# The output projection of the first block moved into the layers' stage, with its gate loads and norms rearranged

## The chip, the cores and the metric

One Trainium2 chip, one of its cores. The metric is the device time of one execution in microseconds (us), the median of three runs. In the profile PE is TensorE, PEld its weight loads, DVE VectorE, ACT ScalarE, POOL GpSimd and SP SyncE, whose DMA queue is SPq.

## What is computed

Two blocks of a network with model width D = 2048 run over 512 tokens. The first block ends with a projection and a gated residual, the second has two layers that begin with a norm of the residual stream:

```python
def hybrid_layer(...):
    ...
        return rms_norm(y.astype(dtype) @ w_out, post_w)

    h_lat = h_lat + gate_l[:, None] * merge(ssd_l, gdn_l, z_l, h_lat.dtype)
...
    for l in range(DEPTH_2):
        h = rmsnorm(x, norm_g[l])
        proj = h @ w_in[l]
        ...
        y = jnp.concatenate([y_a, y_d, y_m], axis=-1) @ w_out[l]
        x = x + y
```

The gate is a third part of silu(c) @ w_ada + b_ada, 2048 values. So between y and the first layer product stand a 2048 x 2048 product, a norm over the result, the gate times it added to x, and a norm over the new x.

## The kernel before

All tensors lie transposed, 16 blocks of 128 features by 512 tokens (KT = 16, LAT = 512). Full precision comes from splitting: a value is rounded to a short format (hi, ScalarE) and the remainder is taken (lo, VectorE), and each product is three matmuls: hi with hi, lo with hi, hi with lo. The program is a row of phases; each phase has one instruction stream per engine, the engines meet at a barrier between phases, and every engine takes its stream strictly in order, waiting on semaphores.

Phase "out" is `project_out`. Its `Stream` brings w_out in 16 loads of 1 MB through two slots on SyncE (L464), ScalarE rounds them (L473), VectorE takes remainders (L479), TensorE multiplies, two output blocks of 128 features at a time over all 16 input blocks (L498, 768 matmuls). y comes in four loads (L2063), is rounded at L2132 and its remainder taken at L2180. After each pair of blocks ScalarE copies the result to `res` (L2123) and squares it (L2126), and TensorE adds the squares over features with a matrix of ones (`add_squares`, L2097). GpSimd loads the gate's part of w_ada in 32 loads of 512 KB into two slots `wg` (L2080), VectorE accumulates them in `gacc` (`add_gate`, L2167 and L2170, 64 steps), and TensorE turns the sum into columns (`turn_gate`, L2103). Behind the last product: the norm (L2196, L2142, L2198), `res` times it (L2202 on VectorE and L2083 on GpSimd by turns), gate and residual into x (L2206), squares of x (L2147), their sums (L2116), a second norm (L2209, L2149, L2211), and x is stored as x1T (L2072).

Phase "lay" is `layers`. Its weights come in units of 512 KB, 8 input blocks for one output block, through a ring of four slots on SyncE (L2394), 144 units a layer. Round a unit (`split`, L2619 on ScalarE, L2778 on VectorE), three units ahead of TensorE (LEAD = 3). A unit's 24 matmuls are at L2482. Between units every engine does what tables by beat (`norm_at`, `score_at`, `turn_at`) assign to it. The layer's input u is made block by block from x and its norm `x_rs` through four slots `four` (`make_u`, L2899 and L2903; ScalarE rounds it at L2727). The first four units go in pairs so that each block of u serves two output blocks. In "lay" the head is

```python
for k in range(0, 4 * LEAD, 4):
    make_u(0, range(k, k + 4))
    split(k // 4)
```

Of the kernel before, what the change touches and what calls it, by code (L numbers as in the profile page):

```python
# [432 lines left out]


class Stream:

    def __init__(self, ph, ctx=True, banks=True, uk=KT // 2, deep=2, slots=2):
        self.UK, self.U, self.deep, self.slots = uk, KT // uk, deep, slots
        self.stage = ph.sb("stage", [P, deep, uk, 256])
        self.whi = ph.sb("whi", [P, slots, uk, 256], F32R)
        self.wlo = ph.sb("wlo", [P, slots, uk, 256], F32R)
        self.w_loaded = [ph.sem(f"w_loaded{j}") for j in range(deep)]  # L450
        self.hi_ready, self.lo_ready = ph.sem("hi_ready"), ph.sem("lo_ready")
        self.unit_done, self.bank_free = ph.sem("unit_done"), ph.sem("bank_free")
        self.lat = [[ph.pb(f"lat{s}{m}") for m in range(2)] for s in range(2)] if banks else None
        self.ctx = [ph.pb(f"ctx{s}") for s in range(2)] if banks and ctx else None


    def load(self, sp, b, pieces, first=False):

        for j in range(self.U):
            if not first or j >= self.deep:  # L460
                sp.wait_ge(self.lo_ready, b * self.U + (j - self.deep + 1))
            for at, src in pieces:
                n = src.shape[2]
                sp.dma_start(self.stage[:, j % self.deep, :, at:at + n], src[:, j * self.UK:(j + 1) * self.UK, :])\  # L464
                    .then_inc(self.w_loaded[j % self.deep], 16)

    def split_hi(self, act, b, loaded, n=256, first=False, pieces=1, units=None):

        for j in units or range(self.U):
            act.wait_ge(self.w_loaded[j % self.deep], loaded + j // self.deep * (16 * pieces))  # L470
            if not first or j >= self.slots:
                act.wait_ge(self.unit_done, b * self.U + (j - self.slots + 1))
            act.activation(self.whi[:, j % self.slots, :, 0:n], self.stage[:, j % self.deep, :, 0:n], ACT.Copy).then_inc(self.hi_ready, 1)  # L473

    def split_lo(self, dve, b, n=256, units=None):

        for j in units or range(self.U):
            dve.wait_ge(self.hi_ready, b * self.U + (j + 1))
            dve.tensor_tensor(self.wlo[:, j % self.slots, :, 0:n], self.stage[:, j % self.deep, :, 0:n],  # L479
                              self.whi[:, j % self.slots, :, 0:n].bitcast(F32), ALU.subtract).then_inc(self.lo_ready, 1)  # L480

    def products(self, pe, b, s, u_hi, u_lo, tiles=2, lat=True, ctx=True, u_ready=None):

        pe.wait_ge(self.bank_free, b + 1)
        for j in range(self.U):
            pe.wait_ge(self.lo_ready, b * self.U + (j + 1))
            for k in range(self.UK):
                kt = j * self.UK + k  # L490
                if u_ready is not None:
                    pe.wait_ge(u_ready, kt + 1)
                for m in range(tiles):
                    for wt, ut, p in ((self.whi, u_hi, 0), (self.whi, u_lo, 1), (self.wlo, u_hi, 2)):
                        w = wt[:, j % self.slots, k, m * P:(m + 1) * P]
                        head, last = kt == 0 and p == 0, kt == KT - 1 and p == 2
                        if lat:
# [2516 lines left out]
```

## Time and profile before

| | us |
|---|---|
| median of 3 runs | 3642.96 |
| lowest, highest | 3642.27, 3644.92 |
| profiled execution | 3644.64 |
| its span, first to last instruction | 3642.8 |

The mean granted clock of TensorE over the span was 0.97 of full speed. A row of the timeline gives start, length, engine, line, operation, output<-input, count, and in brackets how long the engine was idle before it and what released it. A matmul's listed length includes its passage through the array, so that their distance is the difference of two starts. The trace calls a product in full float32 two matmuls.

### The profile page before, as it was taken

How to read it: one execution, taken by the hardware profiler on the slowest of the kernel's cores; microseconds unless marked ns; L12 is line 12 of the kernel's file. 1: busy time of each engine (PE TensorE's matmuls, PEld its weight loads, DVE VectorE, ACT ScalarE, POOL GpSimd, SP SyncE). 2: the span in 40 equal slices, each digit the busy share in tenths (PEclk: the TensorE clock that was granted, in tenths of full speed). 3: DMA queues.
4: the chain of work that ended last, by engine and by line, in shares of the span. 5: the costliest groups of instructions: out<-in, count | busy, mean ns of one | idle time of the engine just before them, and what ended most of it. 6: DMA issues, size and time to landing. Idle time of an engine off the chain costs nothing. (4 is left out here: it accounts for less than half of the span.)

```text
span 3642.8 us, 53291 instructions
## 1 busy us (share of the span) xinstructions
PE 3444.2 (95%) x21996; PEld 2815.5 (77%) x21996; DVE 1715.0 (47%) x2813; ACT 1480.7 (41%) x2296; POOL 323.5 (9%) x342
## 2 busy tenths in 40 slices
PE   7989999999978889889699999999999999999998
PEld 5878888888867878768377777887777777788787
DVE  7665564565525655544744444334235444443332
ACT  6564343344324343232365555322226555632211
POOL 0000230130003223100200000000100000000000
PEclk8999999999988999889799999999999999999999
DMA  9642332233440010066322222333432222233342
GB/s 373 211 131 62 91 106 73 86 98 105 124 156 22 30 48 26 14 221 217 132 87 82 79 80 83 107 98 104 137 113 79 76 81 80 80 99 98 98 139 81
DMA packets 148544, 383.39 MB, mean 105 GB/s; under 512 B 14256, under 2 KB 37040, under 8 KB 148304
## 3 DMA queue, kind: packets, MB, share of 16 engines
q1 hardware_dynamic: 136208, 336.34, 29.3%
q0 software_dynamic: 12096, 43.66, 3.5%
q8 instruction: 175, 2.87, 0.3%
q14 instruction: 65, 0.53, 0.0%
HBM read 350.38 MB, written 29.56 MB: 104 GB/s over the span
## 5 line engine op out<-in xcount | busy, mean ns | idle before, releaser
L2482 PE MATMUL lay_acc<-lay_u_hi,lay_whi 128*128 128x512 f32 x2240 | 897.9, 401 | 0.0
L2482 PE MATMUL lay_acc<-lay_u_hi,lay_wlo 128*128 128x512 f32 x2240 | 874.1, 390 | 0.0
L2482 PE MATMUL lay_acc<-lay_u_lo,lay_whi 128*128 128x512 f32 x2240 | 873.2, 390 | 0.0
L2778 DVE TENSOR_TENSOR lay_wlo<-lay_stage,lay_whi 128x1024 fp32r<-128x1024 f32 x288 | 360.9, 1255 | 525.0 <-ACT lay_whi L2619 524.4
L2482 PEld LDWEIGHTS lay_acc<-lay_u_hi,lay_whi 128*128 128x128 f32 x2240 | 421.5, 188 | 106.8 <-issue 21.9
L2619 ACT ACTIVATE lay_whi<-lay_stage 128x1024 fp32r<-128x1024 f32 x288 | 302.9, 1054 | 473.5 <-PE lay_acc L2482 417.0
L2482 PEld LDWEIGHTS lay_acc<-lay_u_lo,lay_whi 128*128 128x128 f32 x2240 | 421.6, 188 | 90.7 <-issue 6.7
L2482 PEld LDWEIGHTS lay_acc<-lay_u_hi,lay_wlo 128*128 128x128 f32 x2240 | 420.9, 188 | 90.0
L846 PE MATMUL proj_lat<-proj_u_hi,proj_whi 128*128 128x512 f32 x832 | 340.3, 409 | 12.4 <-DVE proj_wlo L1062 12.4
L846 PE MATMUL proj_lat<-proj_u_hi,proj_wlo 128*128 128x512 f32 x832 | 327.8, 394 | 0.0
L1062 DVE TENSOR_TENSOR proj_wlo<-tokens_unit_stage,proj_whi 128x512 fp32r<-128x512 f32 x212 | 154.2, 730 | 367.9 <-ACT proj_whi L956 367.7
L846 PE MATMUL proj_lat<-proj_u_lo,proj_whi 128*128 128x512 f32 x832 | 327.2, 393 | 0.0
L956 ACT ACTIVATE proj_whi<-tokens_unit_stage 128x512 fp32r<-128x512 f32 x212 | 133.2, 629 | 439.5 <-PE proj_ctx L848 278.6
L846 PEld LDWEIGHTS proj_lat<-proj_u_hi,proj_whi 128*128 128x128 f32 x832 | 156.9, 189 | 50.3 <-DVE proj_wlo L1062 12.4
L846 PEld LDWEIGHTS proj_lat<-proj_u_lo,proj_whi 128*128 128x128 f32 x832 | 156.8, 189 | 36.1 <-issue 1.2
L846 PEld LDWEIGHTS proj_lat<-proj_u_hi,proj_wlo 128*128 128x128 f32 x832 | 156.7, 188 | 34.9
L848 PE MATMUL proj_ctx<-proj_u_hi,proj_wlo 128*128 128x256 f32 x448 | 125.9, 281 | 0.0
L848 PE MATMUL proj_ctx<-proj_u_hi,proj_whi 128*128 128x256 f32 x448 | 125.6, 280 | 0.0
L848 PE MATMUL proj_ctx<-proj_u_lo,proj_whi 128*128 128x256 f32 x448 | 125.6, 280 | 0.0
L1663 ACT ACTIVATE gdn_TU<-gdn_U 128x256 f32<-128x256 f32 x96 | 36.9, 384 | 178.5 <-PE gdn_U L1567 178.0
L498 PE MATMUL out_lat<-out_y_hi,out_whi 128*128 128x512 f32 x256 | 102.0, 398 | 2.6 <-DVE out_y_lo L2180 2.6
L498 PE MATMUL out_lat<-out_y_lo,out_whi 128*128 128x512 f32 x256 | 100.4, 392 | 0.0
(414 smaller groups left out, 5478.9 us busy)
## 6 DMA issues: line engine op xcount, KB each, us to landing
lay_stage<-units_dram SPq DMA_DIRECT2D x288, 512.0 KB, 3.5
tokens_unit_stage<-in_units_dram SPq DMA_DIRECT2D x212, 256.0 KB, 2.7
front_stage<-in_w_ada_dram SPq DMA_DIRECT2D x64, 512.0 KB, 5.3
front_stage<-in_w_kv_dram SPq DMA_DIRECT2D x32, 512.0 KB, 4.5
out_stage<-in_w_out_dram SPq DMA_DIRECT2D x16, 1024.0 KB, 5.5
out_wg<-in_w_ada_dram POOLq DMA_DIRECT2D x32, 512.0 KB, 4.8
tokens_x_sb<-scr_arow SPq DMA_DIRECT2D x32, 256.0 KB, 4.3
tokens_x_sb<-in_xT_dram SPq DMA_DIRECT2D x4, 1536.0 KB, 9.8
```

The source lines that it names most:

```text
L498: mm = pe.matmul(self.lat[s][m][:], w, ut[:, kt, 0:LAT], start=head, stop=last)
L846: mm = pe.matmul(banks(t)[0][:], w[:, i % SLOTS, k, :], ut[:, kt, 0:LAT], **at)
L848: mm = pe.matmul(banks(t)[1][:, 0:CTX], w[:, i % SLOTS, k, :], ut[:, kt, LAT:TOK], **at)
L956: act.activation(whi[:, i % SLOTS, :, :], stage[:, i % DEEP, :, :], ACT.Copy).then_inc(hi_ready, 1)
L1062: dve.tensor_tensor(wlo[:, i % SLOTS, :, :], stage[:, i % DEEP, :, :], whi[:, i % SLOTS, :, :].bitcast(F32), ALU.subtract)\
L1663: act.activation(TU[:, d, s % 2, 0:BW], U[d][:, 0:BW], ACT.Copy).then_inc(ev_done[d], 1)
L2482: mm = pe.matmul(bank_of(t)[:], w[:, i % SLOTS, k, :], u[:, kt, :], start=(kt == n == 0), stop=(kt == KT - 1 and n == 2))
L2619: act.activation(whi[:, i % SLOTS, :, :], stage[:, i % DEEP, :, :], ACT.Copy).then_inc(hi_ready, 1)
L2778: dve.tensor_tensor(wlo[:, i % SLOTS, :, :], stage[:, i % DEEP, :, :], whi[:, i % SLOTS, :, :].bitcast(F32), ALU.subtract)\
```

## The change

`Stream` and `project_out` are removed, and their work becomes the head of `layers`:

- **Weights.** w_out is laid out in 32 units of 512 KB (`out_units`), numbered before the layers' units (NX = 32 is added to their semaphore counts), in the same ring of four slots. TensorE works through one output block at a time, after two blocks in a pair; results rotate over four PSUM banks.
- **y** comes as 16 loads of 256 KB through `four`. x is loaded behind it, in four loads of 1 MB, ahead of unit 4.
- **Gate.** SyncE issues 64 loads of 256 KB, four after each of 16 units, into two slots. VectorE does four steps in each of beats 4 to 19 (`g_at`), behind the split of its beat. TensorE turns the sum after units 8, 12, 16 and 20, and VectorE makes the gain `gam` two beats later.
- **Norm of the result.** ScalarE squares each block to `o_sq`; GpSimd adds them up; TensorE sums over features once, in `out_sums`.
- **Norm of the new x** without the new x: with o the result, r its norm and g the gain, the sum of (x + r g o)^2 is the sum of x^2, plus 2 r times the sum of x g o, plus r^2 times the sum of (g o)^2. VectorE makes x g o (`cross_out`), ScalarE (g o)^2 (`square_gated`), GpSimd adds both up; the sum of x^2 comes from `rs` of the first block, squared and inverted.
- Both norms are a logarithm and an exponential on ScalarE (was: root, then reciprocal on VectorE).
- **Tail.** GpSimd scales all 16 blocks by r and stores x1 block by block; VectorE adds block k + 2, makes u of block k and the remainder of k - 1 by turns.
- Buffers that the layers use later share one area `room` with the head's.

Shortened to what the text speaks of:

```diff
@@ layers, SyncE
+                load_y(0)
+                load_out_unit(0)
+                load_y(1)
+                load_out_unit(1)
+                load_y(2)
+                load_y(3)
+                load_out_unit(2)
+                load_out_unit(3)
+                for k in range(4, KT):
+                    load_y(k)
+                for g in range(4):
+                    sp.dma_start(x[:, 4 * g:4 * g + 4, :], dr.xT.rearrange("(k p) t -> p k t", p=P)[:, 4 * g:4 * g + 4, 0:LAT]).then_inc(x_loaded[g], 16)
+                for g in range(NX):
+                    if g + DEEP < NX:
+                        load_out_unit(g + DEEP)
+                    for j in g_at.get(g + 1, ()):
+                        load_gate(j)
@@ layers, GpSimd
+                for k in range(KT + 3):
+                    if k < KT:
+                        pool.tensor_tensor(res[:, k, :], res[:, k, :], o_rs, ALU.mult).then_inc(res_scaled, 1)
+                    if k >= 3:
+                        store_x1(k - 3)
@@ layers, TensorE
+                for g in range(4, NX):
+                    n, h = O_UNITS[g]
+                    if h == 0 and n >= 4:
+                        pe.wait_ge(o_taken, n - 3)
+                    pe.wait_ge(lo_ready, g + 1)
+                    for k in range(UK):
+                        mm = out_products(g, k, False)
+                    mm.then_inc(unit_done, 1)
+                    if g in turn_gate_at:
+                        turn_gate(turn_gate_at[g])
+                out_sums()
@@ layers, VectorE
+                for g in range(1, NX):
+                    split(g + LEAD - NX)
+                    if g in gamma_at:
+                        make_gamma(gamma_at[g])
+                    if g in cross_at:
+                        cross_out(cross_at[g])
+                    for j in g_at.get(g, ()):
+                        add_gate(j)
+                cross_out(KT - 1)
+                make_var()
+                add_out(0)
+                add_out(1)
+                dve.wait_ge(x_rs_ready, 1)
+                for k in range(KT + 1):
+                    dve.wait_ge(x1_added, min(k + 1, KT))
+                    make_u(0, [k])
+                    if k + 2 < KT:
+                        add_out(k + 2)
+                    if k == 4:
+                        split(LEAD)
...
+                def load_gate(j):
+                    if j >= 2:
+                        sp.wait_ge(g_used, j - 1)
```

SyncE, from the start of the projection on. Before (out_stage is w_out, scr_yT is y):

```order
L464 DMA out_stage<-in_w_out_dram 128x8x256 x2
L2061 DMA out_ones<-consts_dram 128x128
L2063 DMA stream_x<-scr_yT 128x4x512 x4
L464 DMA out_stage<-in_w_out_dram 128x8x256 x14
L2068 DMA stream_x<-in_xT_dram 128x16x512
```

Now, the end of the y loads and two beats (lay_stage is the ring, lay_room here the gate's two slots):

```order
L2178 DMA lay_four<-scr_yT 128x512 x12
L2202 DMA stream_x<-in_xT_dram 128x4x512 x4
L2183 DMA lay_stage<-out_units_dram 128x1024 x4
L2189 DMA lay_room<-in_w_ada_dram 128x512 x4
L2183 DMA lay_stage<-out_units_dram 128x1024
L2189 DMA lay_room<-in_w_ada_dram 128x512 x4
```

x now stands ahead of the weights from unit 4 on, and the gate's loads, which GpSimd issued (32 at L2080), stand between the units; this pattern returns 16 times.

VectorE in beats 10 and 11, now (lay_wlo is the split, gacc is in lay_four):

```order
L2715 TENSOR_TENSOR lay_wlo<-lay_stage,lay_whi 128x1024
L2740 TENSOR_TENSOR lay_gam<-lay_tb,all_cols 128x4
L2742 TENSOR_TENSOR lay_gam<-lay_gam,all_cols 128x4
L2750 SCALAR_TENSOR_TENSOR lay_four<-lay_room,lay_gam,stream_x 128x512
L2731 SCALAR_TENSOR_TENSOR lay_four<-lay_room,all_c_lat,lay_four 128x512 x4
L2715 TENSOR_TENSOR lay_wlo<-lay_stage,lay_whi 128x1024
```

Before, a split of 1 MB (L479) and four gate steps stood in turn over twice the matmuls; the gain and the product with x (L2750) are new there.

## Rows read from the trace of the kernel before

**Rows 1.** The page's part 1: busy time, share, instructions.
```profile
PE 3444.2 (95%) x21996; PEld 2815.5 (77%) x21996; DVE 1715.0 (47%) x2813; ACT 1480.7 (41%) x2296; POOL 323.5 (9%) x342
```

**Rows 2.** Stretches: length, busy us of PE, PEld, DVE, ACT, POOL, clock, DMA share, GB/s.
```profile
1547.00:1564.30 17.30, 2.05 (x3) 0.54 (x3) 5.82 (x5) 6.01 (x6) 1.16 (x2) 0.50 0.93 328
1564.30:1753.70 189.40, 189.40 (x817) 152.95 (x818) 87.75 (x93) 47.14 (x54) 15.93 (x30) 0.99 0.55 193
1753.70:1796.00 42.30, 23.89 (x48) 7.85 (x47) 32.62 (x33) 13.51 (x22) 12.97 (x8) 0.77 0.27 100
1796.00:1836.30 40.30, 23.74 (x97) 19.21 (x98) 27.72 (x40) 16.21 (x23) 5.29 (x9) 0.78 0.52 178
```

**Rows 3.** Timeline of PE, first products and one layer unit: start, us, instruction.
```profile
1566.99 0.63 PE L498 MATMUL out_lat<-out_y_hi,out_whi 128*128 128x512 f32 x1
1567.42 0.63 PE L498 MATMUL out_lat<-out_y_lo,out_whi 128*128 128x512 f32 x1
...
1836.26 0.39 PE L2482 MATMUL lay_acc<-lay_u_hi,lay_whi 128*128 128x512 f32 x1
...
1841.70 0.59 PE L2498 MATMUL lay_nb<-lay_sq,lay_half 128*128 128x512 f32 x1
```

**Rows 4.** Timelines of SyncE and ScalarE where the output projection loads.
```profile
1547.62 1.01 SPq L464 DMA_DIRECT2D out_stage<-in_w_out_dram  x2
...
1564.77 2.19 ACT L2132 ACTIVATE out_y_hi<-stream_x 128x512 fp32r<-128x512 f32 x4 [0.52 <-DMA stream_x<-scr_yT]
1567.48 2.19 ACT L2132 ACTIVATE out_y_hi<-stream_x 128x512 fp32r<-128x512 f32 x4 [0.52 <-DMA stream_x<-scr_yT]
```

**Rows 5.** Page, part 6, us to landing; then the 256 KB loads of tile tokens_unit_stage.
```profile
lay_stage<-units_dram SPq DMA_DIRECT2D x288, 512.0 KB, 3.5
...
DMA to landing us min/median/max: 2.4/2.7/8.1
```

**Rows 6.** Groups from 1547 to 1797 us: sums, gate turns, reciprocals.
```profile
L2097 PE MATMUL out_pss<-out_sq,out_ones 128*128 128x512 f32 x32 | 15.1, 595 | 0.0
L2103 PE MATMUL out_pg<-out_ones,out_gacc 128*128 128x1 f32 x32 | 3.8, 240 | 0.0
L2198 DVE RECIPROCAL out_rs<-out_rs 128x512 f32<-128x512 f32 x1 | 3.4, 3354 | 0.7 <-ACT out_rs L2142 0.7
```

**Rows 7.** Timeline where a layer unit is split and its slot loaded again.
```profile
1800.86 1.04 ACT L2619 ACTIVATE lay_whi<-lay_stage 128x1024 fp32r<-128x1024 f32 x1
1801.94 1.23 DVE L2778 TENSOR_TENSOR lay_wlo<-lay_stage,lay_whi 128x1024 fp32r<-128x1024 f32 x1 [1.04 <-ACT lay_whi L2619]
1803.19 0.33 SPq L2394 DMA_DIRECT2D lay_stage<-units_dram  x1
```

**Rows 8.** Timeline of DVE: gate steps in full supply, then waiting for loads.
```profile
1614.36 3.25 DVE L2170 SCALAR_TENSOR_TENSOR out_gacc<-out_wg,all_c_lat,out_gacc 128x512 f32<-128x512 f32 x4
...
1739.27 1.57 DVE L2170 SCALAR_TENSOR_TENSOR out_gacc<-out_wg,all_c_lat,out_gacc 128x512 f32<-128x512 f32 x2 [2.30 <-DMA out_wg<-in_w_ada_dram]
1744.98 1.58 DVE L2170 SCALAR_TENSOR_TENSOR out_gacc<-out_wg,all_c_lat,out_gacc 128x512 f32<-128x512 f32 x2 [1.76 <-DMA out_wg<-in_w_ada_dram]
```

**Rows 9.** Tile out_res: ns min/median/max; then a GpSimd group elsewhere, mean ns.
```profile
L2206 DVE SCALAR_TENSOR_TENSOR stream_x<-out_res,out_gate,stream_x x16: 746/752/1747, 1765.2 to 1787.6; 128x512 f32<-128x512 f32 x16
L2083 POOL TENSOR_TENSOR out_res<-out_res,out_rs x8: 1257/1710/1718, 1763.4 to 1774.7; 128x512 f32<-128x512 f32 x8
L2202 DVE TENSOR_TENSOR out_res<-out_res,out_rs x8: 684/686/1798, 1763.4 to 1786.1; 128x512 f32<-128x512 f32 x8
...
L2434 POOL TENSOR_TENSOR stream_x<-lay_ytmp,lay_gate 128x512 f32<-128x512 f32 x12 | 15.5, 1290 | 470.4 <-DVE lay_ytmp L2843 431.9 <-issue 38.6
```

**Rows 10.** Timeline of ScalarE: logarithm and exponential with their tables.
```profile
1849.94 1.28 ACT L2669 ACT_TABLE_LOAD   x1
1851.24 0.69 ACT L2669 ACTIVATE lay_inv<-lay_nb,lay_eps 128x512 f32<-128x512 f32 x1
1853.24 0.63 ACT L2671 ACTIVATE lay_inv<-lay_inv 128x512 f32<-128x512 f32 x1
```

More of the change, by code:

```diff
@@ L432, in _ @@
                         take_kv(r)
[L435 to L497, printed above, removed]
-                            mm = pe.matmul(self.lat[s][m][:], w, ut[:, kt, 0:LAT], start=head, stop=last)
-                        if ctx:
-                            mm = pe.matmul(self.ctx[s][:, m * CTX:(m + 1) * CTX], w, ut[:, kt, LAT if lat else 0:][:, 0:CTX],
-                                           start=head and m == 0, stop=last, skip_group_check=True)
-            mm.then_inc(self.unit_done, 1)
@@ L2418, in _, with add_up, store_x1 @@
                     pool.dma_start(t[:], dr.consts[:, at:at + P]).then_inc(c_loaded, 16)
+                def add_up(n, total, part, ready, done):
+                    pool.wait_ge(ready, n + 1)
+                    if n == 0:
+                        pool.tensor_copy(total, part).then_inc(done, 1)
+                    else:
+                        pool.drain()
+                        pool.tensor_tensor(total, total, part, ALU.add).then_inc(done, 1)
+                def store_x1(k):
+                    pool.wait_ge(x1_added, k + 1)
+                    pool.dma_start(dr.x1T[k * P:(k + 1) * P, :], x[:, k, :]).then_inc(x1_stored, 16)
+                for g in range(NX + 1):
+                    if g in o_at and o_at[g] < KT - 1:
+                        add_up(o_at[g], o_sum[:], o_sq, o_squared, o_added)
+                    if g in cross_at:
+                        add_up(cross_at[g], cross_sum, cross, o_crossed, cross_added)
+                        add_up(cross_at[g], gated_sum, gated, o_gated, gated_added)
+                pool.wait_ge(o_rs_ready, 1)
+                for k in range(KT + 3):
[3 more added lines that the diff above has]
+                        store_x1(k - 3)
                 load_memory(0)
@@ L2756, in _ @@
                         take(e)
-                    if j == 0 and l < LAYERS:
-                        round_u(2 * l, range(4 * LEAD if i == 0 else 0, KT))
-                    if i + LEAD < NQ_ALL:
+                    if j == 0 and 0 < l < LAYERS:
+                        round_u(2 * l, range(KT))
+                    if i and i + LEAD < NQ_ALL:
                         split(i + LEAD)
@@ L2781, in evacuate, with add_out @@
+                def add_out(k):
+                    dve.wait_ge(res_scaled, k + 1)
+                    dve.scalar_tensor_tensor(out=x[:, k, :], in0=res[:, k, :], scalar=gam[:, k:k + 1], in1=x[:, k, :], op0=ALU.mult, op1=ALU.add)\
+                        .then_inc(x1_added, 1)
                 def evacuate(l, t):
@@ L2783, in evacuate @@
                     src = bank_of(t)[:]
-                    done = NU * l + LAST[t] + 1
+                    done = NX + NU * l + LAST[t] + 1
                     if kind == "q":
```

436 lines of the change are left out of this document (217 added, 219 removed).

## The prediction

> **What bounds the kernel now.** I read the page first, then a table of stretches, then the timelines of the engines around the stage that changes. The page [rows 1] says that TensorE is busy for 95% of the span. The table [rows 2] shows the four stretches the change touches: loading until the first product at 1564.3 us, the products of the output projection (189.4 us, TensorE busy throughout), a tail of 42.3 us without a large product, and 40.3 us in which the layers' first products wait for their input. Until 1564.3 DMA is 93% busy. In the products nothing but TensorE ends a wait; its 768 matmuls stand 0.43 us apart while the granted clock is at 1.2 GHz, the first nine of them, and 0.227 us apart at 2.4 GHz [rows 3]. In the tail and after it the waits go round VectorE, GpSimd and ScalarE. The first four units of the layers end at 1836.3 us (both kernels must reach this point, and all after it is the same work). I measure everything to that point. The profiled execution took 3644.6 us for a span of 3642.8 us, 1.7 us over the median of 3643.0 us.
>
> **Head.** Before, 2 MB of weights and 1 MB of y are needed to start. Now two units of 512 KB and one y tile of 256 KB are. Large transfers bring 1 MB in 2.7 us [rows 4] and a unit of 512 KB alone lands 3.5 us after its issue [rows 5], so 2.2 us of that are latency and 1.3 transfer. Two units and two y tiles, 1.5 MB issued from 1547.6 us [rows 4], land near 1554, and with the split the start comes about 8 us sooner, near 1556. But y now comes through four slots of 256 KB: load 2.7 us [rows 5], rounding 0.6, difference 0.7, hand-over 0.1, 4.1 us for four tiles and a little more where splits stand between, so that SyncE issues the last y tile near 1569. Behind it on the same queue stand the 4 MB of x, 10.8 us at 2.7 us a MB, and only then unit 4: landed at 1569 + 2.2 + 10.8 + 1.3 = 1583.3 us, split (1.04 + 1.23) at 1585.8. VectorE's new reciprocal for the sums of x (3.35 us, as long as the one in [rows 6]) is done by 1577, under the cover of that load. TensorE has by then finished four units (ready near 1580) and waits 6 us. The early start is given back: before, the same 96 matmuls also ended near 1588.
>
> **Products, if TensorE set the pace.** 28 more units of 24 matmuls take 5.44 us each [rows 3], 152.3 us, and four groups of gate turns 0.95 us each [rows 6], 3.8 us. That ends at 1741.9 us, 11.8 us before 1753.7. The gain is mostly the 14 square sums that leave this stretch, 0.76 us each: 189.4 less 9 x 0.43, 759 x 0.227 and three gate turns leaves 10.6 us for them. Their squares still cost ScalarE 0.6 us each, under TensorE; the adding goes to GpSimd.
>
> **Products, as the queues allow.** This is where I expect the loss. The gate needs 64 row blocks of w_ada. Before, GpSimd fetched them as 32 loads of 512 KB, apart from the weights. Now SyncE fetches 64 of 256 KB, four after each weight unit, each waiting on one of two slots. I follow the loop from the end of VectorE's second gate step of one beat to the same step of the next: SyncE issues a gate load (0.33) and behind it the next unit; that lands after 3.5 us [rows 5]; ScalarE rounds it, 1.04 with 0.05 to wake, VectorE takes the difference, 1.23 [rows 7]; two gate steps at 0.81 [rows 8]. Together 7.8 us. VectorE's order permits nothing else, since the split stands ahead of the gate steps of its beat. By the two slots alone, four steps would take 2 x (2.7 + 0.8) = 7.0 us. A row speaks for the mechanism: where VectorE had only gate steps left, it waited 2.3 and 1.8 us for loads, and two slots made 5.7 us [rows 8]. All are above TensorE's 5.44 us a unit.
>
> The lead does not cover this, because TensorE turns the gate itself: after units 8, 12, 16 and 20 it waits for gate steps of beats 7, 11, 15 and 19. Unit 7 lands 4.1 us after unit 4, at 1587.4, is split by 1589.8, and the second gate step ends at 1591.3. Fifteen beats of 7.8 us are 117; nine cross products between them add 0.8 each, 7.2; three gain computations about 0.5 each, 1.5; the last two steps with their load 3.4. VectorE is done with gates at 1720.4 without contention. GpSimd now adds 8 sums of squares and 18 other sums in the same beats; its 1.3 us instruction and VectorE's two-input ones exclude each other: VectorE's 0.69 us became 1.8 and its 0.75 became 1.75 [rows 9]. That is 1 us per meeting; many fall in waits, so I take 8 meetings, between 0 and 13. This gives 1728.4. Then the last turn 0.95, the slow clock of a restart (nine matmuls at 0.43 in place of 0.227, 1.8) and units 21 to 31, 11 x 5.44 = 59.8: the products end at 1791 us, 37 us later than before.
>
> A page weighs against my load times. The Trainium skill, "DMA: Bandwidth & Descriptors", section "Anatomy of one DMA — SWDGE (gpsimd) path", gives about 2.0 us plus bytes over 436 GB/s for a load, an estimate of 2.6 us for 256 KB and 3.2 us for 512 KB. By it a beat is 7.5 us and the result 4.5 us earlier. The rows have 2.7 and 3.5 on the very queue, and I go by them.
>
> **Tail.** Gone are the second phase change with its barrier, the two reciprocals of 3.35 us [rows 6], and the wait for 16 squares of the new x. From the end T of the products: square 0.6, three sums on TensorE at up to 0.94 [rows 6] to T + 2.6; ScalarE copies, squares, loads its table (1.28) and takes the logarithm, T + 3.9; table and exponential, T + 5.9 [rows 10]. VectorE needs five dependent steps of 0.7 (3.7, and about 1 more against GpSimd), ScalarE again logarithm, table, exponential, so that u can start at T + 13.4. Per tile VectorE then has three two-input instructions (add, u, remainder), 1.95 us, and GpSimd scales one tile, holding VectorE up 1 us in 12 of 14: 14 x 1.95 + 12 = 39.3, the last tiles and a split 4.4, TensorE's last six matmuls 1.4. The four layer units end at T + 58.5, against 82.6 before. Without any meeting it would be about T + 45; with every GpSimd instruction whole in the way, T + 65. TensorE's products for a tile, 1.36 us, lie beside this.
>
> **The sum.** 1791 + 58.5 = 1849.5, less 1836.3, is 13 us slower: 3657.8 us for a run like the profiled one, 3656 us against the median. What follows costs nothing: the memory and alibi loads now come after the stores of x1 on GpSimd, near T + 53, yet are used two beats or more after T + 58; if they slipped by more than 10 us, ScalarE's norm of the memory keys would wait.
>
> **Rivals.** (1) **The gate queue does not bind, and it is faster.** It decides if a beat of splits and gates comes below 5.7 us, for instance if the loads on SyncE land in under 2 us when few are on the way (their fastest was 2.4, [rows 5]). Then T = 1741.9 and the total is 1742 + 58.5 - 1836.3 = -36, so 3607 us. For it: VectorE's busy time per beat is only 1.23 + 3.2 (+ 0.8), up to 5.3 us, and before, TensorE never waited for gates. Against it: the two-slot row [rows 8]. A partial form (7.0 us a beat, -12; no meetings in the products, -8; tail T + 47, -11.5) gives 3625 us. Together 0.2. The Trainium skill, "Trainium Kernel Development and Optimization", section "Key Constraints", says that issuing from several engines only saves the sequencer's issue time; by that the move to SyncE costs 64 x 0.33 us of SyncE's time, and this rival is what would follow. No row here shows waits inside a shared queue being free.
> (2) **Gains and losses cancel.** Beats near 7.5 us and few meetings (3 us in place of 8 in the products, T + 54 in the tail): 3656 - 4.5 - 5 - 4.5 = 3642 us. 0.2.
> (3) **Worse than the sum.** Every beat 8.3 us because the unit waits behind the gate load in the queue (+7.5), 13 meetings (+5), tail T + 65 (+6.5): 3675 us. 0.15.
> (4) **The change doesn't do what it says**, u not made tile by tile because GpSimd waits for each store of x1: it scales three tiles ahead of its stores, so this has little room, and is in (3).
>
> **The numbers.** Forecast 0.45 at 3656 us, its own range 3647 to 3668. From 3625 to 3678 us no more than 2 in 10 is left out. A measurement of this kernel tells 0.2%, 7.3 us. Slower by more than that: 0.42 of the forecast's 0.45 (it ends 13 us up) and all of (3), less a little, 0.56. Within: the whole of (2) and the forecast's lower edge, 0.22. Faster: (1) and the lower part of (2), 0.22.
>
> **What would show it.** TensorE idle four times for 5 to 15 us before its gate turns, each ended by VectorE's last gate step; SyncE's queue waiting on gate steps in sum over 80 us; VectorE idle before gate steps, ended by DMA; between two weight units on SyncE 7.5 to 9.5 us in beats 5 to 19, and 5.4 after; products ending 30 to 45 us later than 1753.7; 55 to 62 us from there to the end of the layers' fourth unit; granted clock down after the gaps. Were TensorE at work from 1590 to 1742 without a gap, the third step and with it the sign would be wrong. Were GpSimd's instructions at 1.3 us beside VectorE's at 0.75, the meetings would be.

## The result, and the profile after

The changed kernel takes 3682.5 us, the median of four runs (3679.3 to 3683.8), against 3643.7 us for the kernel before in the same comparison: ratio 1.0110, 95% interval 1.0097 to 1.0123. It is 39 us slower, where 13 us were forecast and 3678 us was the upper end of the range. The profiled execution took 3679.3 us for a span of 3677.4.

First the stretches of the changed kernel that answer to [rows 2]: loading, the first four units, the products up to the last gate step, the rest of the products, the tail to the end of the layers' fourth unit. Columns as there.

```profile
1539.59:1549.48 9.89, 0.00 (x0) 0.03 (x1) 3.27 (x7) 4.10 (x6) 1.15 (x2) 0.50 0.88 320
1549.48:1583.02 33.54, 23.82 (x96) 19.25 (x97) 17.04 (x20) 11.45 (x17) 0.00 (x0) 0.86 0.85 298
1583.02:1742.87 159.85, 105.96 (x432) 86.63 (x432) 90.04 (x97) 32.49 (x44) 42.31 (x27) 0.81 0.47 154
1742.87:1806.35 63.48, 63.38 (x273) 52.66 (x274) 20.09 (x21) 22.12 (x31) 25.53 (x18) 0.96 0.39 127
1806.35:1869.85 63.50, 35.80 (x109) 22.11 (x107) 56.41 (x57) 22.87 (x31) 35.33 (x40) 0.81 0.25 89
```

TensorE is busy for 106 of 160 us in the third row, at a granted clock of 0.81, where before it never paused. Its timeline shows where the 54 us are: four waits for VectorE's gate sum, each ahead of a gate turn (the matmuls that turn a quarter of the gate's sum into columns). The first row of the timeline is another wait, for unit 4, and lies in the stretch before.

```profile
1583.02 0.79 PE L2340 MATMUL lay_sA<-lay_u_hi,lay_whi 128*128 128x512 f32 x1 [9.72 <-DVE lay_wlo L2715]
...
1621.51 0.80 PE L2347 MATMUL lay_tb<-lay_ones,lay_four 128*128 128x1 f32 x3 [8.93 <-DVEq L2734]
...
1661.42 1.01 PE L2347 MATMUL lay_tb<-lay_ones,lay_four 128*128 128x1 f32 x4 [13.69 <-DVEq L2734]
...
1702.43 0.80 PE L2347 MATMUL lay_tb<-lay_ones,lay_four 128*128 128x1 f32 x3 [15.90 <-DVEq L2734]
...
1742.97 1.87 PE L2347 MATMUL lay_tb<-lay_ones,lay_four 128*128 128x1 f32 x8 [15.47 <-DVEq L2734]
```

One beat (what each engine does between two weight units) explains them: the timelines of SyncE, ScalarE and VectorE between two weight units, and under them the sum of SyncE's waits from 1583 to 1743 us (us in total, times, longest).

```profile
1657.96 0.43 SPq L2183 DMA_DIRECT2D lay_stage<-out_units_dram  x1
1659.37 8.87 SPq L2189 DMA_DIRECT2D lay_room<-in_w_ada_dram  x4
1668.29 0.43 SPq L2183 DMA_DIRECT2D lay_stage<-out_units_dram  x1
```
```profile
1661.79 1.06 ACT L2513 ACTIVATE lay_whi<-lay_stage 128x1024 fp32r<-128x1024 f32 x1 [8.04 <-DMA lay_stage<-out_units_dram]
```
```profile
1662.88 1.22 DVE L2715 TENSOR_TENSOR lay_wlo<-lay_stage,lay_whi 128x1024 fp32r<-128x1024 f32 x1 [1.56 <-ACT lay_whi L2513]
1664.02 1.77 DVE L2750 SCALAR_TENSOR_TENSOR lay_four<-lay_room,lay_gam,stream_x 128x512 f32<-128x512 f32 x1
1665.71 0.47 DVE L2728 TENSOR_SCALAR lay_four<-lay_room,all_c_lat 128x512 f32<-128x512 f32 x1
1666.28 1.61 DVE L2731 SCALAR_TENSOR_TENSOR lay_four<-lay_room,all_c_lat,lay_four 128x512 f32<-128x512 f32 x1
```
```profile
SPq L2189 <- DVE lay_four L2731: 108.5, 58, 5.8
SPq L2189 <- DVE lay_four L2728: 28.5, 4, 15.0
```

The ring is closed: the unit issued at 1657.96 is what ScalarE waits for until 1661.79; remainder, cross product and two gate steps follow without a gap until 1667.89; only then does SyncE issue the beat's last gate load, and 0.4 us later the next unit. The sixteen unit loads from 1590.25 to 1739.75 stand 9.97 us apart on average, against TensorE's 5.44 a unit. On the page, the median over all 32 and 64 loads is above those of [rows 5]:

```profile
lay_stage<-out_units_dram SPq DMA_DIRECT2D x32, 512.0 KB, 4.5
lay_room<-in_w_ada_dram SPq DMA_DIRECT2D x64, 256.0 KB, 2.9
```

The 4.5 holds the loads at the stage's start, 12 to 16 us long behind x. In the beats of the ring a unit landed after 4.2 us on average (3.7 to 4.7).

In the tail, VectorE's timeline at two tiles and GpSimd's beside it:

```profile
1826.91 0.74 DVE L2769 SCALAR_TENSOR_TENSOR stream_x<-lay_room,lay_gam,stream_x 128x512 f32<-128x512 f32 x1
1827.57 0.74 DVE L2890 SCALAR_TENSOR_TENSOR lay_four<-stream_x,all_cols,stream_x_rs 128x512 f32<-128x512 f32 x1
1828.23 2.17 DVE L2894 TENSOR_TENSOR lay_u_lo<-lay_four,lay_u_hi 128x512 fp32r<-128x512 f32 x1
1830.32 0.74 DVE L2769 SCALAR_TENSOR_TENSOR stream_x<-lay_room,lay_gam,stream_x 128x512 f32<-128x512 f32 x1
```
```profile
1827.94 0.58 POOL L2246 DMA_DIRECT2D scr_x1T<-stream_x  x1 [1.52 <-DVE stream_x L2769]
1828.55 1.29 POOL L2257 TENSOR_TENSOR lay_room<-lay_room 128x512 f32<-128x512 f32 x1
```

A tile takes 3.41 us: three instructions of 0.68 to 0.74, and 1.5 us in which the third stands behind GpSimd's.

**Where the time went.** All landmarks are now counted from the stage's first load on SyncE, since that load does not come at the same time in every run. Before, it came at 1547.6, the products ended at 206.1 after it and the fourth layer unit at 288.7. Now it comes at 1539.6, and they end at 266.8 and 330.3. So the products ended 60.7 us later, the tail gave 19.1 back, and 1.1 us was lost behind the fourth unit: 42.7 us. The 8.0 us by which the stage began sooner lie in code that the change does not touch; less them it is 34.7 us, and the two profiled spans differ by 34.6.

### The profile page after: what moved, and what is told of

The parts are those of the page before. It is cut to its first block, busy times and chain, and to the rows that moved or that the text cites. A ratio compares the mean times of both kernels' runs of the same rounds, so it can differ in the third digit from the quotient of the medians.

```text
span 3677.4 us, 53435 instructions
## 1 busy us (share of the span) xinstructions
PE 3426.2 (93%) x21942; PEld 2808.8 (76%) x21942; DVE 1748.2 (48%) x2845; ACT 1490.7 (41%) x2318; POOL 393.4 (11%) x379
## 4 chain that ended last, share of the span: by engine, by line
PE 49%; DVE 4%; DMA 3%; ACT 1%; DVEq 0%; issue 0%; SPq 0%; POOL 0%; ACTq 0%
PE lay_acc L2323 41%; DMA lay_stage<-out_units_dram 2%; PE lay_nb L2372 1%; PE lay_sA L2411 1%; PE lay_ob L2429 1%; PE lay_om L2323 1%; DVE lay_four L2731 1%; DVE lay_u_lo L2894 1%; PE lay_tb L2390 1%; DVE lay_four L2890 1%; PE lay_sB L2340 1%; PE lay_acc L2340 1%; DMA lay_room<-in_w_ada_dram 1%; ACT lay_whi L2513 1%; PE lay_sA L2340 0%; DVE lay_wlo L2715 0%
## 5 line engine op out<-in xcount | busy, mean ns | idle before, releaser
L2715 DVE TENSOR_TENSOR lay_wlo<-lay_stage,lay_whi 128x1024 fp32r<-128x1024 f32 x320 | 400.4, 1253 | 597.9 <-ACT lay_whi L2513 597.4
L2513 ACT ACTIVATE lay_whi<-lay_stage 128x1024 fp32r<-128x1024 f32 x320 | 336.8, 1055 | 643.6 <-PE lay_acc L2323 417.3
L775 PEld LDWEIGHTS proj_lat<-proj_u_hi,proj_wlo 128*128 128x128 f32 x832 | 156.4, 188 | 34.7
L1010 DVE SCALAR_TENSOR_TENSOR proj_obuf<-proj_lat,all_cols,proj_obuf 128x496 f32<-128x496 f32 (+1 forms) x128 | 94.3, 736 | 7.2
L2602 ACT ACTIVATE lay_room<-lay_tb 128x512 f32<-128x512 f32 x68 | 40.3, 593 | 135.8 <-PE lay_tb L2390 96.8
## 6 DMA issues: line engine op xcount, KB each, us to landing
tokens_x_sb<-in_xT_dram SPq DMA_DIRECT2D x4, 1536.0 KB, 10.4
```

Of the source, the lines that this page charges most:

```text
L775: mm = pe.matmul(banks(t)[0][:], w[:, i % SLOTS, k, :], ut[:, kt, 0:LAT], **at)
L1010: op = dve.scalar_tensor_tensor(out=o[:, :, b:w - z], in0=x[:, :, b + off:w - z + off], scalar=conv_cols(t, tap)[0], in1=o[:, :, b:w - z], ...
L2513: act.activation(whi[:, g % SLOTS, :, :], stage[:, g % DEEP, :, :], ACT.Copy).then_inc(hi_ready, 1)
L2602: act.activation(dst, tb[:], ACT.Copy).then_inc(taken, 1)
L2715: dve.tensor_tensor(wlo[:, g % SLOTS, :, :], stage[:, g % DEEP, :, :], whi[:, g % SLOTS, :, :].bitcast(F32), ALU.subtract)\
```

## Experiments

Each kernel was profiled and timed against the kernel before (3639 to 3641 us in these comparisons); by its ratio the changed kernel would stand at 3680 there. The last two columns are us from the stage's first load to the end of the products and to the end of the layers' fourth unit.

| run | us | ratio, 95% | products end | fourth unit |
|---|---|---|---|---|
| before | 3643.7 | 1 | 206.1 | 288.7 |
| changed | 3682.5 | 1.0110 (1.0097 to 1.0123) | 266.8 | 330.3 |
| e1_no_gate_loads | 3625.6 | 0.9955 (0.9940 to 0.9970) | 213.7 | 277.2 |
| e2_unit_first | 3659.1 | 1.0045 (1.0030 to 1.0060) | 245.5 | 309.0 |
| e3_four_slots | 3632.3 | 0.9975 (0.9966 to 0.9985) | 217.7 | 281.2 |
| e4_no_adds | 3676.3 | 1.0098 (1.0083 to 1.0113) | 260.6 | 324.5 |
| e5_stores_on_sync | 3680.2 | 1.0107 (1.0089 to 1.0126) | 268.2 | 326.9 |
| e6_x_behind_units | 3682.0 | 1.0121 (1.0099 to 1.0142) | 265.2 | 328.7 |
| e7_vector_scales | 3676.0 | 1.0093 (1.0070 to 1.0116) | 268.7 | 324.7 |
| e8_together | 3604.7 | 0.9904 (0.9886 to 0.9922) | 191.6 | 250.4 |
| e9_gates_from_gpsimd | 3711.9 | 1.0193 (1.0178 to 1.0209) | 295.7 | 359.6 |
| e10_together_2 | 3597.6 | 0.9882 (0.9866 to 0.9899) | 191.9 | 247.9 |
| e11_four_a_beat | 3616.3 | 0.9935 (0.9918 to 0.9951) | 204.8 | 263.6 |

### What the ring is made of

**e1_no_gate_loads.**
```diff
                     if j >= 2:
-                        sp.wait_ge(g_used, j - 1)
+                        return
...
-                    dve.wait_ge(g_loaded[j % 2], 16 * (j // 2 + 1))
+                    dve.wait_ge(g_loaded[j % 2], 16)
```
Expected: 

> Leaves out 62 of the 64 loads of gate rows; VectorE still makes all 64 gate steps, on the same two blocks, so the gate's values are not the reference's. Theory Q (a ring of waits: last gate load of a beat, next unit behind it on SyncE, 4.2 us to land, split, two gate steps, 10.0 us a beat): the ring is gone, a beat falls to VectorE's own work, 1.23 + 0.84 + 4 x 0.9 = 5.7 us, TensorE's 54 us of idle time before the gate turns shrink to 5 to 10, and the time goes to 3625 to 3640 us. Rival V (VectorE's steps, made long by GpSimd's sums, set the beat): beats stay at 9 to 10 us, 3670 to 3685 us.

Measured: 3625.6 us, products 53 us sooner, TensorE idle 6.6 us before one turn and 8.2 us before all of them. VectorE did the same steps, so it is not its work that cost the time. A beat is 6.7 us, above the 5.7 that I wrote, since the steps took 1.05 us each and not 0.9. With nothing else on the way a unit landed in 3.3 to 3.7 us here, against 4.2 in the ring of the changed kernel. Rival V falls.

**e2_unit_first.**
```diff
+                load_out_unit(DEEP)
                 for g in range(NX):
-                    if g + DEEP < NX:
-                        load_out_unit(g + DEEP)
+                    if g + DEEP + 1 < NX:
+                        load_out_unit(g + DEEP + 1)
                     for j in g_at.get(g + 1, ()):
                         load_gate(j)
```
Expected: 

> SyncE issues each weight unit one beat earlier, ahead of the four gate loads that it stood behind; everything else as in the changed kernel. Theory Q: the unit's 0.43 + 4.2 us leave the ring; what is left is the two slots of the gate, 2 x (0.43 + 2.9 + 1.0) = 8.7 us a beat in place of 10.0, 15 beats, so 20 us less: 3657 to 3670 us, and ScalarE no longer waits for units in beats 5 to 19. Rival S (the two slots alone set the beat, the unit only lies beside them): no change, 3678 to 3685 us. Rival V: no change.

Measured: 3659.1 us, products 21.3 us sooner: the whole of the unit's share, from moving it four places up in one queue. The units stand 8.3 us apart now. ScalarE still waits for a unit in 11 of 21 cases, 56 us in sum, against what I wrote, but VectorE comes to it 3 to 8 us later still. What VectorE waits for now is the two slots: 47.9 us for gate loads in the stretch from 1583 to 1743 us.

```profile
L2732 DVE SCALAR_TENSOR_TENSOR lay_four<-lay_room,all_c_lat,lay_four 128x512 f32<-128x512 f32 x60 | 53.7, 894 | 49.8 <-DMA lay_room<-in_w_ada_dram 47.9 <-issue 0.5
```

**e3_four_slots.**
```diff
+        wgs = [wg[:, 0, :], wg[:, 1, :], res[:, 14, :], res[:, 15, :]]
+        WG = len(wgs)
...
-                    if j >= 2:
-                        sp.wait_ge(g_used, j - 1)
+                    if j >= WG:
+                        sp.wait_ge(g_used, j - WG + 1)
```
(and `j % WG` for `j % 2` in the load and the step). Expected: 

> Four slots for gate loads in place of two (the others in the places of result tiles 14 and 15, which are written later); same order on SyncE. Theory Q: SyncE has issued the last gate load of a beat as soon as the fourth step of the beat before is done, so that the unit is on its way a beat ahead; beats fall to VectorE's own 5.7 to 6.5 us, TensorE idle before the turns under 15 us, 3630 to 3645 us. Rival D (the loads themselves are too slow: 1.5 MB a beat take their time to land): beats stay over 8.5 us, 3665 us or more.

Measured: 3632.3 us, products 49 us sooner with the same bytes in the same order; TensorE is idle 10.4 us before three turns. The slots cost no memory, since result tiles 14 and 15 are written after the last gate step. DMA moved 230 GB/s between 1581.8 and 1694.2 us in place of 154, though a unit then took 5.0 us to land and a gate load 3.3. Rival D falls: slower loads, and a kernel faster by 49 us. The same rows of the stretch from 1583 to 1743 us, with 1.1 us of waiting for loads left and steps of 0.995 us:

```profile
L2733 DVE SCALAR_TENSOR_TENSOR lay_four<-lay_room,all_c_lat,lay_four 128x512 f32<-128x512 f32 x60 | 59.7, 995 | 7.0 <-DMA lay_room<-in_w_ada_dram 1.1 <-issue 0.6
```

**e4_no_adds.**
```diff
-                        pool.drain()
-                        pool.tensor_tensor(total, total, part, ALU.add).then_inc(done, 1)
+                        pool.sem_inc(done, 1)
```
Expected: 

> GpSimd's 42 add-ups in the products are left out (the sums keep their first term), so the norms are not the reference's; all waits stay. Theory Q with the meetings as a smaller term: gate steps 0.75 to 0.81 us in place of 1.2 in the beats where a sum ran, about 0.8 us less in each of 13 beats, 3668 to 3675 us. Rival V (GpSimd's meetings are what made the beat 10 us instead of 7.8): beats at 7.8 us, 3645 to 3655 us.

Measured: 3676.3 us; a beat is 9.51 us in place of 9.97, products end 6.2 us sooner. The gate steps fell from 0.88 us to 0.76, as said, but the gain is half of the 12 us that I wrote. It is not that GpSimd's sums cost little. From the end of the remainder to the end of the second gate step VectorE took 3.02 us a beat with them and 2.17 without, which is 12.9 us in the ring's 15 beats for the meetings (a meeting is an instruction of VectorE held up by one of GpSimd's), where the prediction had 8. But the unit landed 0.37 us later, 4.57 us for 4.20, which takes 5.5 us back. The changed kernel itself shows why: where the two gate loads ahead of the unit were issued 1.2 to 1.4 and 0.4 us before it, it took 4.2 to 4.7 us (8 beats), and where VectorE's longer steps put the first of them 2.0 us before it, 3.7 to 4.1 (7 beats).

**e6_x_behind_units.** `x`'s four loads stand behind `load_out_unit(7)` and ahead of the first gate load:
```diff
-                for g in range(4):
-                    sp.dma_start(x[:, 4 * g:4 * g + 4, :], dr.xT.rearrange("(k p) t -> p k t", p=P)[:, 4 * g:4 * g + 4, 0:LAT]).then_inc(x_loaded[g], 16)
                 for g in range(NX):
                     if g + DEEP < NX:
                         load_out_unit(g + DEEP)
+                    if g == 3:
+                        for q in range(4):
+                            sp.dma_start(x[:, 4 * q:4 * q + 4, :], dr.xT.rearrange("(k p) t -> p k t", p=P)[:, 4 * q:4 * q + 4, 0:LAT]).then_inc(x_loaded[q], 16)
```
Expected: 

> The 4 MB of x are loaded behind weight units 4 to 7 and ahead of the first gate load, in place of ahead of them. TensorE's 9.7 us wait for unit 4 goes. Theory Q: the gate's ring starts no sooner (its first load stands behind the same bytes), and TensorE waits for it at the first turn, 9.7 us longer: products end where they did, 3679 to 3685 us. Rival H (the head's wait is a loss of its own, added to the others): 3671 to 3674 us.

Measured: 3682.0 us. The wait for unit 4 is gone, and the first turn waits for 17.3 us in place of 8.9:

```profile
1619.28 1.01 PE L2348 MATMUL lay_tb<-lay_ones,lay_four 128*128 128x1 f32 x4 [17.34 <-DVEq L2735]
```

So of TensorE's 9.7 us at unit 4 hardly any cost time by itself: products end 1.6 us sooner.

**e9_gates_from_gpsimd.** `load_gate` moves from SyncE's program to GpSimd's, behind the add-ups of each beat:
```diff
                         add_up(cross_at[g], gated_sum, gated, o_gated, gated_added)
+                    if g == 3:
+                        pool.wait_ge(lo_ready, 4)
+                    for j in g_at.get(g + 1, ()):
+                        load_gate(j)
```
Expected: 

> Gate loads issued by GpSimd again, still 64 of 256 KB in two slots, each beat's four behind the add-ups of the beat before; SyncE has the units alone. If only SyncE's shared queue were at fault (rival K), units would run ahead and the gate would keep up: 3630 to 3645 us. Theory Q (queue and two slots each cost their part, 21 us for the first and 28 for the second in the runs so far): the two slots stay, at GpSimd's own issue and landing 2 x (0.6 + 3.3 + 1.0) = 9.8 us a beat at least, and 1.3 to 3.9 us of sums stand in the same queue: 9 to 10.5 us a beat, no better than with the units ahead on SyncE, 3660 to 3690 us.

Measured: 3711.9 us, 29 us over the changed kernel and 22 over my range. A round of four gate steps took 11.7 us on average, where 9 to 10.5 was written. SyncE has the units alone, and it did not help. From one pair of loads to the next, GpSimd's timeline:

```profile
1659.48 0.54 POOL L2240 DMA_DIRECT2D lay_room<-in_w_ada_dram  x1 [3.81 <-DVE lay_four L2733]
1660.33 0.54 POOL L2240 DMA_DIRECT2D lay_room<-in_w_ada_dram  x1 [0.31 <-DVE lay_four L2733]
1663.75 1.66 POOL L2234 TENSOR_TENSOR lay_room<-lay_room,lay_four 128x512 f32<-128x512 f32 x1 [2.89 <-issue]
1665.58 2.05 POOL L2234 TENSOR_TENSOR lay_room<-lay_room,lay_four 128x512 f32<-128x512 f32 x1 [0.17 <-issue]
1667.58 1.09 POOL L2240 DMA_DIRECT2D lay_room<-in_w_ada_dram  x2
1672.70 0.54 POOL L2240 DMA_DIRECT2D lay_room<-in_w_ada_dram  x1 [4.04 <-DVE lay_four L2730]
```

VectorE's step at 1663.53 frees the last slot, but the next load is issued at 1667.58, behind two sums and a pause of 2.9 us ahead of them. What that pause is, no run tells (in the products there are eight such, 24.7 us in sum); the add-up starts with a drain, right behind two loads. A round took 13.2 us (1659.48 to 1672.70). I had counted the sums beside the two-slot time, and they stand in it. Before, the same engine issued the gate's loads with nothing else in its queue. The Trainium skill, "Trainium Kernel Development and Optimization", section "Key Constraints", has it that issuing from several engines saves only issue time; here it cost 29 us one way and a place in the queue gave 21 the other (e2), since what a queue's order decides is who waits behind whom.

The run settles one thing more. Its units have SyncE's queue to themselves, and still land later where gate loads are on the way. Loads by size and median us to landing, first from 1596 to 1645 us, where two gate loads went out within 2.7 us before each unit, then from 1653 to 1710, where they went out behind it:

```profile
lay_room<-in_w_ada_dram POOLq DMA_DIRECT2D x22, 256.0 KB, 3.1
lay_stage<-out_units_dram SPq DMA_DIRECT2D x6, 512.0 KB, 4.2
```
```profile
lay_room<-in_w_ada_dram POOLq DMA_DIRECT2D x17, 256.0 KB, 3.1
lay_stage<-out_units_dram SPq DMA_DIRECT2D x5, 512.0 KB, 3.5
```

So the later landing in the ring goes with what is on the way at that time, whichever engine issued it, and not with a shared queue. The wait of the unit's issue for the gate step does come from the shared queue.

### The tail

**e5_stores_on_sync.**
```diff
                 for i in range(NQ_ALL):
+                    if i == 7:
+                        for k in range(KT):
+                            sp.wait_ge(x1_added, k + 1)
+                            sp.dma_start(dr.x1T[k * P:(k + 1) * P, :], x[:, k, :]).then_inc(x1_stored, 16)
```
and GpSimd's loop holds the 16 products alone, behind a wait for the last cross product. Expected: 

> The 16 stores of x1 go out from SyncE, between weight units 6 and 7 of the layers, in place of GpSimd, so that GpSimd scales its 16 tiles in one go. In the changed kernel a tile took 3.4 us, one VectorE instruction in three being 2.15 us long. Theory M (GpSimd's two-input sum and VectorE's instructions exclude each other; its DMA issues cost VectorE nothing): GpSimd is done 22 us after the exponential, VectorE then takes 1.95 us a tile; 6 to 10 us less from the end of the products to the end of the layers' fourth unit (63.5 to 54 to 57), 3672 to 3677 us. Rival P (GpSimd's DMA issues are what makes the instruction long): all tiles at 1.95 us, 17 us less, 3665 us.

Measured: 58.7 us from the end of the products to the fourth unit, against 63.5: less than I wrote, and the timed runs (3680.2 us) do not tell it from the changed kernel. VectorE's timeline says how a meeting goes when GpSimd works without a pause: each VectorE instruction waits for one of GpSimd's, and after the last they run at their own length.

```profile
1836.09 1.76 DVE L2889 SCALAR_TENSOR_TENSOR lay_four<-stream_x,all_cols,stream_x_rs 128x512 f32<-128x512 f32 x1
1837.77 1.75 DVE L2893 TENSOR_TENSOR lay_u_lo<-lay_four,lay_u_hi 128x512 fp32r<-128x512 f32 x1
1839.44 0.74 DVE L2768 SCALAR_TENSOR_TENSOR stream_x<-lay_room,lay_gam,stream_x 128x512 f32<-128x512 f32 x1
1840.11 0.74 DVE L2889 SCALAR_TENSOR_TENSOR lay_four<-stream_x,all_cols,stream_x_rs 128x512 f32<-128x512 f32 x1
```

So one of GpSimd's products costs VectorE 1.0 us here, and 1.5 us in eight meetings of the changed kernel. There VectorE's instruction starts 0.3 us before the product (1828.23 against 1828.55) and still ends behind it. Two meetings of the changed kernel in which it starts 0.2 and 0.3 us after the product cost 1.0 us, though a DMA issue stands ahead of that product too:

```profile
1838.16 0.58 POOL L2246 DMA_DIRECT2D scr_x1T<-stream_x  x1 [1.51 <-DVE stream_x L2769]
1838.77 1.36 POOL L2257 TENSOR_TENSOR lay_room<-lay_room 128x512 f32<-128x512 f32 x1
```
```profile
1838.93 1.75 DVE L2890 SCALAR_TENSOR_TENSOR lay_four<-stream_x,all_cols,stream_x_rs 128x512 f32<-128x512 f32 x1
```

As far as these rows show, the price goes by when VectorE's instruction begins, and not by the issue itself. To have VectorE do the same product costs 0.69.

**e7_vector_scales.**
```diff
                 def add_out(k):
-                    dve.wait_ge(res_scaled, k + 1)
+                    dve.tensor_tensor(res[:, k, :], res[:, k, :], o_rs, ALU.mult)
+                    dve.drain()
```
Expected: 

> VectorE scales the result tiles itself in the tail, GpSimd only stores. Theory M: no meetings; the variance's steps take 4 us in place of 6.2, a tile four instructions of 0.67 us and a drain, 2.8 us in place of 3.4, though the first four tiles are no longer scaled ahead: 57 to 60 us from the end of the products to the end of the layers' fourth unit in place of 63.5, 3675 to 3680 us. Rival (GpSimd's help is worth its meetings): 65 us or more, 3684 us or more.

Measured: 56.0 us for the tail, 2.69 us a tile, 3676.0 us. GpSimd's help costs 7.5 us more than it saves. Its DMA issues cost VectorE nothing by themselves; an instruction that starts while GpSimd issues a store keeps its 0.68 us:

```profile
1834.18 0.54 POOL L2246 DMA_DIRECT2D scr_x1T<-stream_x  x1 [2.15 <-DVE stream_x L2768]
```
```profile
1834.47 0.68 DVE L2893 TENSOR_TENSOR lay_u_lo<-lay_four,lay_u_hi 128x512 fp32r<-128x512 f32 x1
```

By the time alone the intervals of the two kernels overlap; the landmark carries the verdict.

### A version without the ring

**e8_together.** e2, e3 and e5, and:
```diff
-    g_at = {G_FIRST + j // 4: range(j, j + 4) for j in range(0, NG * GK, 4)}
+    g_at = {G_FIRST + j // 3: range(j, min(j + 3, NG * GK)) for j in range(0, NG * GK, 3)}
...
+        gaccs = [gacc, res[:, 13, :]]
...
+                    for q in range(4):
+                        if g == 6 + 4 * q:
+                            sp.dma_start(x[:, 4 * q:4 * q + 4, :], dr.xT.rearrange("(k p) t -> p k t", p=P)[:, 4 * q:4 * q + 4, 0:LAT]).then_inc(x_loaded[q], 16)
```
with turns, gains and cross products set behind each quarter's last step. Expected: 

> Together: four slots for the gate, units a beat ahead of the gate loads, three gate steps a beat in beats 4 to 25 (two accumulators in turn) in place of four in 4 to 19, x in four loads of 1 MB behind units 11, 15, 19 and 23, stores of x1 from SyncE. Theory Q: no ring binds and VectorE's beat is 1.23 + 0.84 + 3 x 0.9 = 4.8 us, under TensorE's 5.44: first product 10 us after the stage's first load, four units done at 34, then 28 x 5.44 + 3.8 + 2 = 158: products end 192 us after the stage's first load in place of 266.8 (before: 206.1); with the tail at 55 us the time is 3595 to 3610 us. Rival V (VectorE is next): beats over 5.44 us and idle time before turns, 3615 us or more.

Measured: 3604.7 us, the products ending at 191.6 us where 192 was written; the tail took 58.8 us where 55 was written, since GpSimd still scales. Between 1576.8 and 1734.7 TensorE is busy all but 1.6 us, at full clock:

```profile
1576.80:1734.70 157.90, 156.28 (x704) 129.36 (x703) 123.97 (x116) 54.52 (x75) 70.22 (x45) 1.00 0.72 236
```

**e11_four_a_beat.** As e8, with the change's own tables and one accumulator. Expected: 

> As the run with all changes together (3604.7 us, products end 191.6 us after the stage's first load), but with four gate steps a beat in beats 4 to 19 and one accumulator, as the changed kernel has them. Theory W (with the rings gone, VectorE's work is next: 1.23 + 0.84 + 4 x 1.1 us, with turns and gains about 6.5 us a beat against TensorE's 5.44): gates done near 37 + 16 x 6.6 = 143 us after the stage's first load, products end at 143 + 1.9 + 11 x 5.44 = 205 us, 3613 to 3620 us. Rival Q0 (any schedule without the rings runs at TensorE's pace, thinning out the steps gave nothing): products end at 190 to 195 us, 3602 to 3608 us.

Measured: 3616.3 us, products at 204.8 where 205 was written. Without the ring VectorE's work is next, and thinning the steps out, with the second accumulator that goes with it, is worth 13 us at the landmark and 12 in the time.

**e10_together_2.** e8 with e7's two lines. Expected: 

> As the run with all changes together (3604.7 us), and VectorE scales the result tiles in the tail in place of GpSimd. From the end of the products to the end of the layers' fourth unit 58.8 us there, 56.0 where VectorE scaled: 2.8 us less, 3598 to 3605 us. Rival: the same or more, 3605 to 3610 us.

Measured: 3597.6 us, ratio 0.9882 (0.9866 to 0.9899): 42 us, or 1.2%, faster than the kernel before and, by the two ratios, 83 us faster than the change. The tail is 56.0 us, as in e7, and the fourth unit 2.5 us sooner than in e8. The median is 7 us lower and 0.4 below the range; the intervals of the two ratios overlap, so that only the 2.5 at the landmark is shown.

**before_again.** The kernel before, unchanged. Expected: 

> The kernel before, unchanged, profiled once more: where its stage begins. The runs of the changed kernel and its variants, with the same code ahead of the stage, began it between 1538.2 and 1543.1 us, the kernel before in its one profile at 1547.6. If that is scatter of the part upstream, it begins here between 1538 and 1548 us, and the sum from the stage's start on is the fair comparison; if it is 1547 again, something in the kernel before slows the part ahead.

Measured: the stage begins at 1539.05 us.

```profile
1539.05 1.81 SPq L464 DMA_DIRECT2D out_stage<-in_w_out_dram  x2
```

The fourth layer unit ends 288.7 us after that, as in the first profile, and the span is 3634.3 us against 3642.8. So it is scatter of the part upstream (1538.2 to 1543.1 us in the variants), and the first profile was a late one.

## Why the prediction was right or wrong

Right in sign and in mechanism, wrong in size: 42.7 us counted from the stage's start, where the sum had 13.2. The steps that failed:

- **Products, as the queues allow: landing of the unit in the ring.** I took 0.33 + 3.5 + 0.05 us from the end of a gate step to ScalarE's start, from [rows 5], where a unit travels alone. It was 0.40 to the issue and 4.22 from there, 0.74 more, over 15 beats 11 us. e1 and e9 show why: with no gate load on the way the unit lands in 3.3 to 3.7 us, also where the gate loads have another queue. I had the row, but not for a unit with two loads of 256 KB just ahead of it. By the formula of the Trainium skill, "DMA: Bandwidth & Descriptors", section "Anatomy of one DMA — SWDGE (gpsimd) path", a beat would have been shorter still (7.5 us against my 7.8 before crosses and meetings); it has no term for what else is on the way, and the measurement decides against both. The section is about loads that GpSimd issues, and these were SyncE's; where GpSimd issued the 256 KB loads, they took 3.1 us (e9) for its estimated 2.6.
- **Products: price of the meetings.** With crosses and meetings I had 8.9 us a beat; it was 9.97, 15.8 us in sum. What the landing leaves of that, 4.7 us, is the meetings: I had 8 us, and e4 puts them at 12.9.
- **Head: when the gate's first beat can start.** The second gate step of beat 4 ended at 50.3 us, not 43.7. SyncE issued the last y tile 1.1 us later than I had. Then I let x's 4 MB and unit 4 come at 2.7 us a MB (388 GB/s), the rate of two loads in [rows 4], 14.3 us in all with the latency, and it was 18.5. The DMA engines were 97% busy and moved 354 GB/s, and units 4 to 7 travelled together with x and landed within 4 us of each other, unit 4 only 15.7 us after its issue. From the landing of unit 7 to the gate step it was 1.5 us more, half of it a first gate step of 1.52 us. Together with the beats that makes the last gate step 22.5 us late (203.3 for 180.8), and the products 23.4.
- **Tail: price of a meeting.** 63.5 us for 58.5. The times up to the exponential were right to 0.1 us (T + 5.9). The variance's five steps then took 6.1 us for my 4.7, since three of them stood beside GpSimd's products, and u began 1.3 us late (T + 14.7). The other 3.7 us are the tiles: I priced a meeting at 1 us from [rows 9]; it was 1.5 for the eight of eleven in which VectorE's instruction began 0.3 us before the product, 1.8 for the first, which stood across two products, and 1.0 for two, 15.7 us in sum for my 12. e5 has 1.0 where the issues are gone, so the row was right for its own case.
- **Last**, 1.1 us behind the fourth unit that I had at nothing. It isn't the moved loads: up to the last product of the layers the changed kernel takes 0.7 us less than the one before, and from there to the end 1.7 more (13.7 us for 12.0, and 12.1 in e5). Some variants lose up to 4.2 us in the last layers; why, no run tells.

22.5 + 0.9 + 5.0 + 1.1 = 29.5, the difference of 42.7 and 13.2; the 0.9 is the last group of turns, 1.87 us in place of 0.95 at the low clock.

Right: four waits before turns, 54 us in sum (I gave 5 to 15 us each; they were 8.9 to 15.9); SyncE waiting on gate steps 137 us (over 80); TensorE set back by the gate alone, so that the wait at unit 4 cost nothing extra, which e6 confirms; the early first product (9.9 us after the first load, before 16.7) given back. Rival (1) needed four slots: with them TensorE's waits fell to 10 us (e3). Rival (3) named "the unit waits behind the gate load in the queue" and put it at 7.5 us and 0.15; e2 measures the whole place in the queue at 21 us, of which my own sum held 0.33 + 3.5 a beat. The range was too narrow because even rival (3) added only 12.5 us to the beats with their meetings (15.8 were missing), 6.5 to the tail (5.0 were) and nothing to the head (6.6 were).

What stays open: why an instruction of VectorE that begins ahead of GpSimd's product waits for it all the same, the pause of 2.9 us ahead of GpSimd's sums in e9, and how much of e8's gain over e3 belongs to x's later loads and how much to the units' place, which were not run apart.

## What to carry to other kernels

When a load is moved into a shared in-order queue, write down the ring that its wait closes: whatever stands behind it in the queue, the engine that needs that, and the step that frees the slot. If the ring returns to the same slot, every term of it, landing included, is paid per beat; the cure is a slot more or a place further up in the queue, and a tile that is written later can lend the slot. Price such a ring with landings taken under the load of that stretch, not from transfers that travel alone. And what lengthens one term can shorten another: without GpSimd's sums the gate loads moved closer to the unit, and its landing took back 5.5 of 12.9 us.

## What the runs showed of the hardware

- A load of 512 KB landed in 3.3 to 3.7 us with nothing else on the way (e1), in 3.7 to 4.1 with two loads of 256 KB issued 2.0 and 0.4 us before it and 4.2 to 4.7 with 1.2 and 0.4 (the changed kernel), and in 5.0 when four slots keep more on the way (e3). It was the same where those loads came from another engine's queue, 4.2 (e9). The kernel with the slowest landings of these (e3) was 49 us ahead of the changed kernel at the end of the products.
- A two-input instruction of VectorE beside GpSimd's back-to-back products takes 1.75 us in place of 0.74 (e5), and 2.15 where it begins 0.3 us before a product (the changed kernel, eight times). Beside a DMA issue alone it keeps its length (0.68, e7). The product itself takes VectorE 0.69. An instruction with one tile input is held up too: the first gate step of a quarter took 0.99 us on average beside GpSimd's sums and 0.48 without them (e4).
- The granted clock over the stretch of the gate steps (112 to 160 us long) was 0.81 with four pauses of 9 to 16 us, 0.94 with three of 2 to 5 (e3) and 1.00 with one of 1.6 (e8). A gate turn took 1.87 us behind a pause of 15.5 us, at 1.2 GHz, and 1.05 behind the short one in e8.
